# Squares of the second norm behind the first feed-forward units, own banks for the last w_out products, later starts for four chains of small steps

### What is the reference?

```python
for l in range(DEPTH):
    xn = rmsnorm(xp, norm_mix[l])
    q, k, v, qi, ki, wi, u, gv = project(xn, w_in[l], pos_p)
    a = dsa_prompt(q, qi, wi, k, v, ki, pos_p)          # top-k of index scores, then attention
    gvn = rmsnorm(jax.nn.gelu(gv), gate_norm[l])
    bmix = jax.nn.gelu(u) * spatial_prompt(gvn, w_spatial[l], b_spatial[l])
    xp = xp + jnp.concatenate([a, bmix], axis=-1) @ w_out[l]
    xp = xp + sq_relu_ffn(rmsnorm(xp, norm_ffn[l]), w_ff1[l], w_ff2[l])
    ...                                                  # the same for xs, with the cache
y_prompt = rmsnorm(xp, norm_final)
```

### Which lines change?

The squares of the second norm move from the passage behind w_out into the first four feed-forward units, two in each, and the sum and its read (r2b) from unit 1 to unit 5. The last eight half-products of w_out take banks 2 to 7, 0 and 1, one each, and each of the first four units waits only for the adds of its own two banks. The transposes (TR_AT) and index products begin one or two ticks later, attention items three, the q transposes one, the spatial mix two.

```diff
--- before.py
+++ after.py
@@ -65,6 +65,8 @@
     S_WA = S_OUT + 4
     S_FFN = S_WA + 4
     UNITS = 2 * KT * GROUPS
+
+    SSB_AT = 5
     SLOTS = S_FFN + 2 * KT * GROUPS
 
     TILE_ORDER = [0, 1, SMP] + list(range(2, NPT))
@@ -88,6 +90,8 @@
     WOUT = [(1, j, half) for j in range(KT) for half in range(2)] + [(0, j, half) for half in range(2) for j in range(KT)]
     NWO = len(WOUT)
 
+    WO_BANK = [(NB + w) % 2 for w in range(NWO - KT)] + [2, 3, 4, 5, 6, 7, 0, 1]
+
     def cols(t):
         return slice(t * P, t * P + ROWS[t])
 
@@ -108,14 +112,14 @@
     def ready_q(a):
         return max(unit_end((Q0, TILE_ORDER[a])), unit_end((Q1, TILE_ORDER[a])))
 
-    ITEM_AT = [ready_q(0) + 8 + (5 * i) // 2 for i in range(NI)]
-
-    TR_AT = [16, 16, 17, 17, 19, 19, 30, 31, 39, 40, 42]
+    ITEM_AT = [ready_q(0) + 11 + (5 * i) // 2 for i in range(NI)]
+
+    TR_AT = [18, 18, 19, 19, 21, 21, 32, 33, 40, 41, 43]
     KI_TR, QI_TR, SP_TR, K_TR = range(0, 2), range(2, 6), range(6, 8), range(8, 11)
-    INDEX_AT = [22 + 2 * p for p in range(NX)]
-
-    Q_BACK = [max(ready_q(a) + 5, ITEM_AT[PAIRS * (a - 1) - 1] + 1 if a >= 2 else 0) for a in range(NT)]
-    MIX_AT = [unit_end((U1, t)) - 4 for t in TILE_ORDER]
+    INDEX_AT = [24 + 2 * p for p in range(NX)]
+
+    Q_BACK = [max(ready_q(a) + 6, ITEM_AT[PAIRS * (a - 1) - 1] + 1 if a >= 2 else 0) for a in range(NT)]
+    MIX_AT = [unit_end((U1, t)) - 2 for t in TILE_ORDER]
 
     for n in range(2, S_OUT):
         c = n // 2
@@ -640,9 +644,14 @@
                     act.wait_ge(xT_evac, 2 * NT)
                 if 0 < stage < 2 * DEPTH:
                     s.activation(xh[:, j, :], x[:, j, :], ACT.Copy, scale=gain(stage, j)).then_inc(xh_ready, 1)
-                if base + j >= 2:
-                    act.wait_ge(ss_added, base + j - 1)
-                s.activation(sq[:, j % 2, :], x[:, j, :], ACT.Square).then_inc(sq_ready, 1)
+                if stage % 2 == 0:
+                    square(base + j)
+
+            def square(n):
+
+                if n >= 2:
+                    act.wait_ge(ss_added, n - 1)
+                s.activation(sq[:, n % 2, :], x[:, n % KT, :], ACT.Square).then_inc(sq_ready, 1)
 
             for t in range(NT):
                 for half in range(2):
@@ -807,6 +816,9 @@
                         last.then_inc(f1_relu, 1)
                         act.wait_ge(f1_relu, FT * l + f + 1)
                         s.activation(vh[:, f % KT, :], rl2[:, f % 2, :], ACT.Square).then_inc(h_high, 1)
+                        if u < KT // 2:
+                            for j in (2 * u, 2 * u + 1):
+                                square(KT * (2 * l + 1) + j)
                     elif g == GROUPS - 1:
                         feed(u % KT, 2 * l + 2)
                     if l < DEPTH - 1 or u < UNITS - NSLOT:
@@ -1037,7 +1049,7 @@
                 def wo_add(w):
                     _, j, half = WOUT[w]
                     dve.wait_ge(wo_done, NWO * l + w + 1)
-                    v.tensor_tensor(x[:, j, HALVES[half]], x[:, j, HALVES[half]], bank[(NB + w) % 2][:, 0:HALF], ALU.add)\
+                    v.tensor_tensor(x[:, j, HALVES[half]], x[:, j, HALVES[half]], bank[WO_BANK[w]][:, 0:HALF], ALU.add)\
                         .then_inc(wo_added, 1)
 
                 row_mean(l)
@@ -1122,7 +1134,7 @@
                             feed(j - 1, KT * (2 * l + 2), 2 * l + 2)
                     if l < DEPTH - 1 or u < UNITS - NSLOT:
                         split_lo(N0 + S_FFN + u + NSLOT)
-                    if u == 1:
+                    if u == SSB_AT:
                         dve.wait_ge(ssb_done, l + 1)
                         for half in range(2):
                             last = v.tensor_scalar(r2b[:, HALVES[half]], bank[half][:, 0:HALF], 1.0 / D, EPS,
@@ -1202,13 +1214,14 @@
                             pe.wait_ge(last_free, N7 * l + (N7 if half else turn("o_tr", NT - 2) + 1))
                         if w < 2:
                             pe.wait_ge(proj_evac, NU * l + NU - 1 + w)
-                        else:
-                            pe.wait_ge(wo_added, NWO * l + w - 1)
+                        elif WO_BANK[w] in WO_BANK[:w]:
+                            before = max(n for n in range(w) if WO_BANK[n] == WO_BANK[w])
+                            pe.wait_ge(wo_added, NWO * l + before + 1)
                     wh, wl = (b.rearrange("p (k n) -> p k n", k=KH)[:, :, (j % 2) * P:(j % 2 + 1) * P]
                               for b in slot((S_OUT if h else S_WA) + j // 2))
                     for k in (2 * part, 2 * part + 1):
                         for m, (b, a) in enumerate(((wh, vh), (wh, vl), (wl, vh))):
-                            last = mm(bank[(NB + w) % 2][:, 0:HALF], b[:, k, :], a[:, KH * h + k, HALVES[half]],
+                            last = mm(bank[WO_BANK[w]][:, 0:HALF], b[:, k, :], a[:, KH * h + k, HALVES[half]],
                                       start=k == 0 and m == 0, stop=k == KH - 1 and m == 2)
                     if part == 1:
                         last.then_inc(wo_done, 1)
@@ -1408,9 +1421,9 @@
                     ah, al = (xh, xl) if f < KT else (vh, vl)
                     if u >= 4:
                         pe.wait_ge(*unit_read(UNITS * l + u - 4))
-                    elif u == 0:
-                        pe.wait_ge(wo_added, NWO * (l + 1))
-                    if u == 3:
+                    else:
+                        pe.wait_ge(wo_added, NWO * (l + 1) - KT + 2 * u + 2)
+                    if u == SSB_AT + 2:
                         pe.wait_ge(ssb_read, l + 1)
                     for k in range(KT):
                         if u == 0:
@@ -1422,8 +1435,9 @@
                                 last = mm(bank[b0 + half][:, 0:HALF], w[:, k, :], a[:, k, HALVES[half]],
                                           start=k == 0 and m == 0, stop=k == KT - 1 and m == 2)
                     last.then_inc(unit_done, 1)
-                    if u == 1:
+                    if u == SSB_AT:
                         pe.wait_ge(ss_added, KT * (2 * l + 2))
+                        pe.wait_ge(*unit_read(UNITS * l + SSB_AT - 2))
                         for half in range(2):
                             last = mm(bank[half][:, 0:HALF], ones[:, :], ssacc[:, HALVES[half]], start=True, stop=True)
                         last.then_inc(ssb_done, 1)
```

### Where does the old version spend its time?

The page is one execution under the profiler, slowest core; times in us unless marked ns, Lnnn a source line. Parts: engine busy times, 40 slices in busy tenths (PEclk is TensorE's granted clock), DMA queues, the critical chain, the costliest instruction groups (busy, mean ns, idle before and its releaser), DMA issues.

```text
span 1389.0 us, 23953 instructions
## 1 busy us (share of the span) xinstructions
PE 1336.8 (96%) x10189; PEld 1318.2 (95%) x10189; DVE 744.7 (54%) x1318; ACT 507.7 (37%) x880; POOL 128.4 (9%) x203
## 2 busy tenths in 40 slices
PE   5999999989999999999999999997999999999997
PEld 4899999989999999999998999997999999999997
DVE  5398965564434344444638987536543444444353
ACT  6463465333123133133336527534321412322322
POOL 4302110210000000000222121003000000000011
PEclk8999999999999999999999999998999999999998
DMA  6123121123232322322321212112323222232311
GB/s 195 32 62 84 32 77 32 32 75 92 77 87 82 85 83 79 89 77 77 96 88 47 75 56 62 31 32 64 89 76 86 82 86 82 77 92 76 86 52 69
DMA packets 169259, 102.48 MB, mean 74 GB/s; under 512 B 6920, under 2 KB 167616, under 8 KB 169152
## 3 DMA queue, kind: packets, MB, share of 16 engines
q1 hardware_dynamic: 169152, 100.94, 25.1%
HBM read 96.98 MB, written 3.95 MB: 73 GB/s over the span
## 4 chain that ended last, share of the span: by engine, by line
PE 85%; DVE 10%; ACT 2%; POOL 1%; issue 1%; DMA 1%; SPq 0%; POOLq 0%; DVEq 0%; ACTq 0%
PE pair L1422 59%; PE pair L1179 8%; PE pair L1211 6%; PE pair L1347 3%; DVE score L934 2%; DVE ring_lo L835 2%; DVE m L932 2%; PE pair L1313 2%; PE pair L1326 1%; DVE xl L840 1%; PE pair L1274 1%; PE pair L1280 1%; PE pair L1255 1%; PE pair L1243 1%; PE pair L1373 1%
## 5 line engine op out<-in xcount | busy, mean ns | idle before, releaser
L631 ACT ACTIVATE ring_hi<-ring_raw 128x1024 fp32r<-128x1024 f32 x176 | 184.5, 1051 | 249.4 <-PE pair L1422 248.7
L835 DVE TENSOR_TENSOR ring_lo<-ring_raw,ring_hi 128x1024 fp32r<-128x1024 f32 x176 | 225.8, 1286 | 40.7 <-ACT ring_hi L631 33.1
L1422 PE MATMUL pair<-xh,ring_hi 128*128 128x288 f32 x1024 | 222.0, 298 | 8.9 <-issue 8.9
L1422 PE MATMUL pair<-xl,ring_hi 128*128 128x288 f32 x1024 | 221.4, 298 | 0.0
L1422 PE MATMUL pair<-xh,ring_lo 128*128 128x288 f32 x1024 | 221.0, 297 | 0.0
L1422 PE MATMUL pair<-vl,ring_hi 128*128 128x288 f32 x1024 | 219.4, 295 | 0.0
L1422 PE MATMUL pair<-vh,ring_hi 128*128 128x288 f32 x1024 | 219.3, 295 | 0.0
L1422 PE MATMUL pair<-vh,ring_lo 128*128 128x288 f32 x1024 | 219.2, 295 | 0.0
L1179 PE MATMUL pair<-ring_hi,xh 128*128 128x256 f32 (+1 forms) x640 | 184.7, 289 | 11.2 <-DVE xl L840 10.2
L1179 PE MATMUL pair<-ring_lo,xh 128*128 128x256 f32 (+1 forms) x640 | 180.6, 282 | 0.0
L1179 PE MATMUL pair<-ring_hi,xl 128*128 128x256 f32 (+1 forms) x640 | 180.6, 282 | 0.0
(11 more groups left out here) (168 smaller groups left out, 1776.8 us busy)
## 6 DMA issues: line engine op xcount, KB each, us to landing
ring_raw<-in_w_ff SPq DMA_DIRECT2D x128, 512.0 KB, 4.0
ring_raw<-in_w_in SPq DMA_DIRECT2D x32, 512.0 KB, 4.1
ring_raw<-in_w_out SPq DMA_DIRECT2D x16, 512.0 KB, 3.5
late<-in_x_prompt SPq DMA_DIRECT2D x4, 512.0 KB, 5.4
out_y_prompt<-late SPq DMA_DIRECT2D x4, 512.0 KB, 2.6
q<-in_w_spatial SPq DMA_DIRECT2D x2, 512.0 KB, 4.3
gate_bc<-in_gate_norm SPq DMA_DIRECT2D x2, 256.0 KB, 5.4
out_k_prompt<-z SPq DMA_DIRECT2D x2, 256.0 KB, 4.5
```

Of the source, the lines that this page charges most:

```text
L631: s.activation(ring_hi[:, n % NSLOT, :], ring_raw[:, n % NRAW, :], ACT.Copy).then_inc(hi_ready, 1)
L835: v.tensor_tensor(ring_lo[:, n % NSLOT, :], ring_raw[:, n % NRAW, :], ring_hi[:, n % NSLOT, :].bitcast(F32), ALU.subtract).then_inc(lo_rea ...
L1422: last = mm(bank[b0 + half][:, 0:HALF], w[:, k, :], a[:, k, HALVES[half]], start=k == 0 and m == 0, stop=k == KT - 1 and m == 2)
```

### How long did it take before?

| what | value |
|---|---|
| median of 3 runs | 1390.18 us (1389.63 to 1391.34) |
| the profiled execution, its span | 1390.84 us, 1389.0 us |
| TensorE, VectorE, ScalarE, GpSimd busy | 96%, 54%, 37%, 9% |
| TensorE busy in 258 to 285 us, and in 931 to 958 us | 18.97 and 18.83 us of 27 |
| granted clock of TensorE there | 0.92 and 0.91 |
| the chain that ended last in 254 to 263 us: 72 matmuls of w_out | 9.59 us, so 1.6 us for 12 |
| copy to xh, square, high part of a weight on ScalarE | 0.78, 0.67, 1.04 us |
| feed-forward, the chain from 301.60 us: 2976 matmuls | 396.79 us, so 6.4 us for a unit of 48 |
| waits of TensorE in the attention part, both layers | for qT 4.1, wi 2.3, qi 1.7, the spatial mix 1.6 us |

### Faster or slower?

The kernel needs nearly the same time, 0.41% less.

| | before | after |
|---|---|---|
| median | 1390.18 us | 1384.34 us (1383.09 to 1385.83, 5 runs) |
| ratio | | 0.9959, 95% interval 0.9944 to 0.9973 |
| profiled execution, its span | 1390.84, 1389.0 us | 1384.84, 1383.0 us |

The kernel is 5.8 us faster where 28 were forecast. Two marks on ScalarE cut each layer in two: the start of the first copy of a K/V unit into z, and the start of the first copy to xh behind w_out. The end of the second part is the first read of unit 0.

The account below looks back on a forecast made before the run. TensorE is never idle over the feed-forward units, so only its waiting or slow time can be won: 23 us behind w_out plus 5 in the attention part, 28 in all, for 1362 us, 8 times in 10 within 1355 to 1371.

Parts of the forecast that it names:

- The passage: From w_out into the first feed-forward unit: a pair falls from 6.3 to 4.7 us, saving 11.6 us per layer, 23 in all.
- The later starts: Attention part: later ticks let VectorE catch up before TensorE asks, giving perhaps 5 us of about 10.
- The exposed copy: Behind w_out: each pair of adds still pays for one copy that nothing hides, 0.79 us of its 4.7.
- the 0.1 of hand-over: Behind w_out: each pair also pays about 0.1 us for hand-over, within its 4.7 us.
- The reason given for the stretched operations: Behind w_out: VectorE's subtract takes 0.82 us alone and 1.95 beside GpSimd, so GpSimd's additions leave the passage.
- The clock in the passage: Behind w_out: TensorE's gaps shrink to about 1 us, so its clock should hold.
- The squares behind the first units: First feed-forward units: the squares fit behind units of 6.3 us, in which ScalarE and VectorE have slack.
- The strongest way to the other side: End of w_out: later steps crowd in, late VectorE hands over h_low late, undoing both gains; about 1394 us, slower 0.02.

### Why was the prediction wrong?

**The outcome and its main cause.** 28 us were forecast, 23 from the passage behind w_out and 5 from the later starts; the kernel gained 5.8. The passage is worth 26.7 us: with it alone, all starts as before, the kernel took 1363.5 us. The later starts cost 20.8 us of that. About two thirds come from two steps that changed places with long neighbours in VectorE's queue. The schedule is a table of numbered ticks of TensorE's work, and each engine takes its steps in the order of their ticks. The weight splits kept their ticks while VectorE's last remainders of qi (the low parts of the index queries) and its first copy of the spatial mix out of PSUM moved two ticks later, which put each behind a pair of splits (2.7 and 2.35 us). For qi the same happened on ScalarE, with 2.0 us of splits ahead of the copies that the remainders read. With the later starts kept and only those two pairs of splits moved behind the steps again, the kernel took 1370.3 us, 14.0 less than 1384.3. The rest, 6.8 us, goes with the later attention items and q transposes: with only these later the kernel took 7.3 us more than with the passage alone.

**The passage: right.** The forecast took a pair of row blocks from 6.3 to 4.7 us and ended unit 0 at 282.6 where it had been 294.3, 11.6 us per layer. The passage went from 30.1 to 17.6 us in both layers, 12.5 each. A pair took 4.26 us (the adds of the third and fifth row block start at 277.93 and 282.19). The exposed copy is there as forecast, 0.85 us of idle time in each pair. But each operation starts some 0.08 us before the recorded end of the one ahead, four times in a pair, and the 0.1 of hand-over did not come. The reason given for the stretched operations held too: the subtract took 1.95 us while GpSimd added and 0.81 with the squares gone. The Trainium skill, "SBUF — State Buffer", section "SBUF: two separate sides", says that VectorE and GpSimd share a port pair as an exclusive lock, also where a VectorE operation reads two inputs from SBUF beside a GpSimd operation that reads SBUF. The trace of before agrees: a split that began at 268.47, while GpSimd ran until 269.07, ended at 270.15, 1.1 us after GpSimd and 1.7 after its own start; alone such a split takes 1.22.

```profile
267.57 1.50 POOL L519 TENSOR_TENSOR ssacc<-ssacc,late 128x576 f32<-128x576 f32 x1 [1.31 <-ACT late L645]
268.47 1.68 DVE L835 TENSOR_TENSOR ring_lo<-ring_raw,ring_hi 128x1024 fp32r<-128x1024 f32 x1 [0.34 <-ACT ring_hi L631]
```

**The clock in the passage: right.** The forecast expected it to hold. The granted clock was 0.89 from 258 to 304 us and is 1.00. The 7.7 us of idle time that went and an estimated 5 us of clock make 12.8, against the 12.5 us by which the passage is shorter.

**The squares behind the first units: right.** The forecast let them run beside the first feed-forward units. They fit. GpSimd's additions now stretch a weight split there (1.93 us from 295.50), but TensorE waited for nothing in unit 1 and later, in the kernel with the passage alone as in the kernel after.

**The later starts: wrong, and this is the step that failed.** The forecast read the waits of TensorE in the attention part (qT 4.1, wi 2.3, qi 1.7, mix 1.6 us) as time that TensorE came too early, and reckoned that a later start lets VectorE catch up. It looked at each waited-for step and not at what else stands in VectorE's table at the new tick. VectorE takes its steps in the order written. A step given a later tick is not only asked for later, it is also done later, behind all that the table holds in between.

- First inversion. The splits of the weights for the second half of the gate values stand at VectorE's ticks 22 and 23, and at 21 and 22 on ScalarE. The last remainders of qi moved from tick 21 to 23, behind both, and their copies on ScalarE from 20 to 22, behind both as well. The wait for qi went from 0.9 to 3.4 us, the clock fell to 0.59 of full speed from 72 to 76 us, and the first top-k step began at 80.84 us where it had been 76.11. Moving that pair of splits alone, on both engines, took 7.4 us off and brought the wait to 0.8. How much of it is ScalarE's order and how much VectorE's was not measured apart.
- Second inversion. The splits for the first half of the queries stand at ticks 82 and 83, the first mix copy moved from 81 to 83. The second mix product needs the bank that this copy empties. Its wait went from 0.8 to 2.5 us, with a granted clock of 0.50 (1.2 GHz) from 130 to 135 us. Moving this pair too took another 6.6 us off and brought the wait to 1.1.
- The items and q transposes. With only these later the kernel took 1370.8 us, 7.3 more than with the passage alone, with qi and the mix in their old order, so they are a loss of their own. The wait of the first item for qT went (2.0 us per layer), and in its place the transposes on the same bank waited for the same late step (2.5), w_out's seventeenth product waited 1.2 for vl of the fourth tile, and an item 1.1 for nmax. The wait moved to the next reader and did not shrink: the q transposes came one tick later (0.7 us where nothing waits), but VectorE's first copy into qT began at 161.84 us where it had been 158.69, behind 3 us more of top-k steps.

The Trainium skill, "PSUM — Partial Sum Buffer", section "Engine vs sequencer instructions", states that the queues of ScalarE, VectorE and GpSimd are strict FIFO. The trace agrees: the remainders of qi began at 69.43 us, the moment the two splits ended, though the first of ScalarE's four copies for them had begun at 67.16 and took 0.54.

**The strongest way to the other side: half right.** The forecast named later steps that crowd into the end of w_out and a VectorE behind with top-k. Crowding into w_out is real but small, 1.2 us per layer for vl. Most was lost long before w_out. TensorE waited for nothing behind GpSimd's moved additions.

**What stays open.** The parts do not add up in every order: putting the items back in the full change gave 3.1 us, while adding them to the passage cost 7.3. Part of this is the clock, which fell in different places from kernel to kernel. These sizes also compare runs beside which the kernel before took 1389.4, 1390.2 or 1391.0 us, so they hold to 1 or 2 us; by the kernel before on its own chip the two pairs of splits gave 13.2 us and the items cost 8.9. About 1.2 us per layer of the items' 3.7 is in no wait that the trace names. Other steps changed places with splits too, among them the copies of kT, for which TensorE now waits 0.4 us per layer, and score steps of the later items near the splits of w_out, where no wait of TensorE is named; none of these was tried apart. The spatial mix alone put back was not tried either. That later transposes and mix cost nothing once the order is kept rests on two kernels of like time, 1370.3 us with them late and the splits moved, 1370.8 with them as before and the splits in place, both with late items.

### What carries over to other kernels?

When a step of a static schedule is moved by a tick or two, compare the order of each engine's queue before and after, not only the distance between producer and reader: here the loss came where a step fell behind a long unrelated piece, and moving that piece too repaired it. A wait on a step that is late since its engine is busy is not removed by asking later with the step itself moved along; the next reader inherits it. And measure the parts of a combined change apart: here one part gave 26.7 us and the other took 20.8 back.

### What did the runs show of the hardware?

The length of a wait alone did not settle whether TensorE's clock falls. In the kernel before, the wait of 2.0 us for qT was followed by a granted clock of 0.66 from 160 to 165 us, and the second layer shows the same (0.85 and 0.81 from 830 to 840 us). With the passage alone the same wait, 2.0 us in both layers, left the clock at 1.00, and the attention part was 1.1 us per layer shorter. With both pairs of splits moved, a wait of only 1.1 us for the mix was followed by 0.72 from 124 to 130 us in the first layer and by 1.00 in the second. With only the transposes and index products put back, the wait of 2.5 us for the mix was followed by 1.00 from 130 to 135 us in the first layer and by 0.65 from 795 to 800 us in the second. So a removed wait may bring its own length alone, or that and some 2 or 3 us of clock (an estimate: 0.50 and 0.82 over the 10 us from 130 us in the changed kernel are 3.4 us), and a forecast should carry that as spread.
